# Moving two key steps, the turns and a value step of the sample ahead of prompt tile 1's heads, in a decoder layer's attention stage

## The chip, the core and the metric

The program runs on one core of one Trainium2 chip. The metric is the device time of one execution in microseconds, the median of the runs. TensorE (PE in the rows) does the matmuls and writes them to PSUM; VectorE (DVE), ScalarE (ACT) and GpSimd (POOL) work on what lies in PSUM and SBUF; SyncE (SP) issues DMA transfers, and so does GpSimd here. Each engine works through its own queue in order, and engines wait for each other by semaphores.

## What is computed

One inference step of a hybrid decoder layer for a prompt of 512 tokens and a sample group of 8 sequences with 4 new tokens each, all in float32. It projects the input, runs a state-space mixer and a sparse attention side by side, mixes both, attends to a memory of 256 tokens, and ends with an expert layer that picks 16 of 16384 experts per head. The change lies in the sparse attention:

```python
def sparse_attend(q, k_sel, v_sel, valid, bias):
    logits = jnp.einsum('bthd,btkhd->bthk', q, k_sel).astype(jnp.float32) * (ATT_HEAD_DIM ** -0.5)
    logits = logits + jnp.moveaxis(bias, -1, 2).astype(jnp.float32)
    logits = jnp.where(valid[:, :, None, :], logits, -jnp.inf)
    p = jax.nn.softmax(logits, axis=-1).astype(v_sel.dtype)
    return jnp.einsum('bthk,btkhd->bthd', p, v_sel)
```

For the prompt each query attends to its best 128 keys, by an index score, of the keys up to its own position. For the sample each query attends to its best 256 of 2048 cached keys and the new ones; the cache lies in pages of 128 keys that a page table names. The kernel computes the logits of all keys and masks those that were not picked.

## The kernel before

`stage_attention` is one stage between two barriers of all engines. It does two things at once, interleaved by hand.

**The prompt** is done in four tiles of 128 queries, `attend(t)` for t = 0 to 3, with (t + 1) * 128 keys each. Of its 8 heads two make a pair. Per head TensorE computes the logits (`qk`, L1082), VectorE adds bias and mask (L1454 to L1458), ScalarE takes the exponential (L1301), TensorE turns the probabilities (`turn`, L1093), ScalarE copies them out (`spread`, L1310), and TensorE multiplies with the values (`pv`, L1100). The queries of the next pair are issued inside the current one. When all heads are done, VectorE scales the result into `att` (L1471), and TensorE turns it (`turn_out`, L1125). The argument `between` of `attend` names the sample's steps that stand behind each pair.

**The sample** is done in two halves of four sequences, g = 0 and 1. `k_step(i)`, i = 0 to 15, computes the logits of 256 cached keys for the four sequences of half i // 8 (L1186); the last two steps of a half start with bias matmuls (L1179), and the very last one ends with the new keys (L1193, L1196). ScalarE copies the logits out (`logits`, L1345 to L1352). `sample_masks(g)` spreads the mask over the rows with matmuls (L1219), and VectorE puts it on the logits (L1530); ScalarE takes one large exponential (`sample_exp`, L1357). `sample_turn(g)` turns the probabilities (L1232, copied out by ScalarE at L1367 and L1371), and `v_step(i)`, i = 0 to 15, multiplies them with 256 cached values (L1245).

**The pages** of keys and values pass through one ring of 12 slots, `kv_first` and `kv_rest` (the latter in the tile `kidx`). A slot holds two pages of one sequence, and a step of the sample uses four slots, so the ring holds three steps. SyncE loads the even units and GpSimd the odd ones (`load_units`, L1056), in the order of the 16 key steps and then the 16 value steps, and each load waits until the step three before its own has been computed:

```python
                if n >= KV_RING:
                    eng.wait_ge(*used((n - KV_RING) // HB))
```

The order on each engine is the order in which the code is written. `sample_turn(0)` waits until the logits of all 16 key steps have been copied out, as its PSUM banks 5 and 6 are those of the key steps. A value step has its own bank, 7 for the first half.

The functions with their lines:

Of the kernel before, what the change touches and what calls it, by code (L numbers as in the profile page):

```python
# [959 lines left out]
def stage_attention(c):  # L960
# [15 lines left out]
    with ExitStack() as es:  # L976
# [54 lines left out]
        def arrived(n):  # L1031

            return kv_in[n % KV_RING], 16 * UP * (n // KV_RING + 1)

        def unit(kind, i, b):

            return (kind * 2 * NST + i) * HB + b
# [24 lines left out]
        with nc.Block() as block:  # L1062
# [14 lines left out]
            def _(pe):  # L1077
# [7 lines left out]
                def attend(t, between):  # L1085

                    def turn(h):
                        n = t * H + h
                        pe.wait_ge(s["exp"], n + 1)
                        if n >= 2:  # L1090
                            pe.wait_ge(s["pt"], n - 1)
                        for k in range(t + 1):
                            ins = nc.tensor.transpose(bank[2 + h % 2][:, k * P:(k + 1) * P],  # L1093
                                                      E[:, h % 2, k * P:(k + 1) * P], c.ident[:])
                        ins.then_inc(s["tr_mm"], 1)

                    def pv(h):
                        pe.wait_ge(s["pt"], t * H + h + 1)
                        for k in range(t + 1):
                            ins = nc.tensor.matmul(bank[4][:, h * HD:(h + 1) * HD], PT[:, h % 2, k],  # L1100
                                                   c.v[:, k, h * HD:(h + 1) * HD], start=k == 0, stop=k == t)
                        ins.then_inc(s["pv_mm"], 1)

                    if t:
                        qk(t, 0)
                        qk(t, 1)
                        pe.wait_ge(s["attT"], t)
                        pe.wait_ge(z["masked"], NKC + 1)
                    for pair in range(4):
                        turn(2 * pair)  # L1110
                        if pair < 3:
                            qk(t, 2 * pair + 2)
                            qk(t, 2 * pair + 3)
                        turn(2 * pair + 1)
                        pv(2 * pair)
                        pv(2 * pair + 1)
                        for step, i in between.get(pair, ()):
                            step(i)
# [48 lines left out]
                def k_step(i):  # L1167

                    g, q = i // NST, i % NST
                    m = g * (NST + 1) + q  # L1170
                    if i == 0:
                        pe.wait_ge(z["qblk"], 1)
                        pe.wait_ge(z["sc_past"], 1)
                        pe.wait_ge(z["sc_new"], 1)
                    if m >= 2:
                        pe.wait_ge(z["logit"], m - 1)
                    near = q - (NST - 2)
                    if near >= 0:
                        nc.tensor.matmul(bank[5 + m % 2][:, 0:KS], RB[:].rearrange("k b h t -> k (b h t)"),  # L1179
                                         oh[:, near * KS:(near + 1) * KS], start=True, stop=False)  # L1180
                    for b in range(HB):
                        pe.wait_ge(*arrived(unit(0, i, b)))
                    for k in range(4):
                        for b in range(HB):
                            kk = slot(unit(0, i, b)).rearrange("p (j k n) -> p k j n", j=UP, k=4)
                            ins = nc.tensor.matmul(bank[5 + m % 2][b * HT:(b + 1) * HT, 0:KS],  # L1186
                                                   Q[:, g, k, b].rearrange("p h t -> p (h t)"), kk[:, k],
                                                   start=k == 0 and near < 0, stop=k == 3)
                    ins.then_inc(z["log_mm"], 1)
                    if q == NST - 1:  # L1190
                        m += 1
                        pe.wait_ge(z["logit"], m - 1)
                        nc.tensor.matmul(bank[5 + m % 2][:, 0:NS], RB[:].rearrange("k b h t -> k (b h t)"),  # L1193
                                         oh[:, 512:PART], start=True, stop=False)
                        for k in range(4):
                            ins = nc.tensor.matmul(bank[5 + m % 2][:, 0:NS],  # L1196
                                                   Q[:, g, k].rearrange("p b h t -> p (b h t)"), c.kT[:, k, SEQ:NT],
                                                   start=False, stop=k == 3)
                        ins.then_inc(z["log_mm"], 1)
# [7 lines left out]
                def sample_masks(g):  # L1207
                    pe.wait_ge(z["mask"], 1)
                    pe.wait_ge(z["logit"], (g + 1) * (NST + 1))
                    if g == 0:  # L1210
                        pe.wait_ge(s["pt"], H)
                    else:
                        pe.wait_ge(z["pt"], 5)
                    for q in range(NKC + 1):
                        n, part = g * (NKC + 1) + q, min(q, NKC - 1)
                        if n >= 2:
                            pe.wait_ge(z["masked"], n - (q > 0))
                        w, at = (512, 0) if q < NKC else (NS, 512)
                        nc.tensor.matmul(bank[((7, 3), (6, 5))[g][q % 2]][:, 0:w], exp_rows[part * NS:(part + 1) * NS, g],  # L1219
                                         mskS[part * NS:(part + 1) * NS, at:at + w], start=True,  # L1220
                                         stop=True).then_inc(z["mask_mm"], 1)
# [32 lines left out]
                def sample_out(g):  # L1254
                    pe.wait_ge(z["om"], g + 1)
                    for k in range(4):
# [14 lines left out]
                k_step(12)  # L1271
                sample_limits()
                k_step(13)
                sample_masks(0)
                k_step(14)
                turn_out(0)
                attend(1, {0: ((k_step, 15), (sample_turn, 0), (v_step, 0)), 1: ((sample_masks, 1), (v_step, 1)),
                           2: ((v_step, 2),), 3: ((v_step, 3),)})
                turn_out(1)
                attend(2, {0: ((v_step, 4),), 1: ((v_step, 5),), 2: ((v_step, 6),), 3: ((v_step, 7),)})  # L1280
                turn_out(2)
# [10 lines left out]
            def _(act):  # L1292
# [46 lines left out]
                def logits(i):  # L1339
                    g, q = i // NST, i % NST  # L1340
                    m = g * (NST + 1) + q
                    act.wait_ge(z["log_mm"], m + 1)
                    dst = LS[:, g, q * KS:(q + 1) * KS]
                    if q < NST - 2:
                        nc.scalar.activation(dst, bank[5 + m % 2][:, 0:KS], ACT.Identity,  # L1345
                                             bias=farb[:, 0:1]).then_inc(z["logit"], 1)
                    else:
                        nc.scalar.activation(dst, bank[5 + m % 2][:, 0:KS], ACT.Copy).then_inc(z["logit"], 1)
                    if q == NST - 1:
                        m += 1  # L1350
                        act.wait_ge(z["log_mm"], m + 1)
                        nc.scalar.activation(LS[:, g, PAST:NKEY], bank[5 + m % 2][:, 0:NS],  # L1352
                                             ACT.Copy).then_inc(z["logit"], 1)
# [6 lines left out]
                def sample_turn(g):  # L1360
                    if g:
                        act.wait_ge(z["pv_mm"], g)
                    for q in range(5):
                        n = 5 * g + q
                        act.wait_ge(z["tr_mm"], n + 1)
                        if q < 4:
                            nc.scalar.activation(PTS[:, 4 * q:4 * q + 4],  # L1367
                                                 bank[5 + n % 2][:].rearrange("p (k r) -> p k r", k=4),
                                                 ACT.Copy).then_inc(z["pt"], 1)
                        else:  # L1370
                            nc.scalar.activation(PTS[0:NS, NPAGE], bank[5 + n % 2][0:NS, 0:P],  # L1371
                                                 ACT.Copy).then_inc(z["pt"], 1)
# [9 lines left out]
                for i in range(4):  # L1382
                    logits(i)
                attend(0, {0: ((logits, 4), (logits, 5)), 1: ((logits, 6), (logits, 7)),
                           2: ((logits, 8), (logits, 9), (logits, 10))})
                for i in range(11, 14):
                    logits(i)
                sample_exp(0)
                logits(14)
                turn_out(0)  # L1390
                attend(1, {0: ((logits, 15), (sample_turn, 0)), 2: ((sample_exp, 1),)})
                turn_out(1)
                attend(2)
                turn_out(2)
# [1790 lines left out]
```

## Time and profile before

| | us |
|---|---|
| median of 3 runs | 2160.57 (2160.51 to 2166.61) |
| the profiled execution's own time | 2160.03 |
| its span, first to last instruction | 2158.3 |
| TensorE busy | 1983.3 (92%) |
| VectorE busy | 1591.0 (74%) |
| ScalarE busy | 846.3 (39%) |
| GpSimd busy | 581.5 (27%) |

The attention stage lies at about 384 to 595 us of the span. All times in the rows count from the start of the span. A timeline row gives the start and the length of a run of equal instructions on one engine; the length of a row of several instructions holds the short gaps in it. PE is the row of the matmuls, SPq that of the DMAs which SyncE issues. In brackets stands how long the engine had been idle before, and what ended the wait. A window row gives start and end, the length, then the busy us and the instructions of PE, PEld (weight loads), DVE, ACT and POOL, the granted clock of TensorE as a share of 2.4 GHz, the mean busy share of the 16 DMA engines, and what they moved in GB/s. The landing row is that of the slots in the tile `kidx`: us from issue to landing of one DMA, shortest, median and longest.

### The profile page before, as it was taken

Reading aid. Unit: us, or ns where it says so; the run is one execution under the profiler, and the core shown is the slowest. Engines: PE = TensorE matmul, PEld = TensorE weight load, DVE = VectorE, ACT = ScalarE, POOL = GpSimd, SP = SyncE. Lnnn points to the kernel's source line nnn. Section 1 sums busy time; section 2 is a strip of 40 time slices with the busy share of each in tenths; the row PEclk is TensorE's granted clock in tenths of the full one; section 3 lists DMA queues with packets and bytes.
Section 4 is the critical chain, followed back from the end, with each engine's and each line's share of the span. In section 5 each row is a group of like instructions: output and inputs, shape, how many; then the busy total and the mean of one; then the engine's idle time right before and its main releaser. Section 6 shows DMA issues by size and latency. Waiting matters only on the chain.

```text
span 2158.3 us, 32256 instructions
## 1 busy us (share of the span) xinstructions
PE 1983.3 (92%) x10400; PEld 1611.5 (75%) x10400; DVE 1591.0 (74%) x3167; ACT 846.3 (39%) x1721; POOL 581.5 (27%) x601
## 2 busy tenths in 40 slices
PE   8998998678879889999999899998969999999996
PEld 6774666334445558889999899998967888888885
DVE  4564265865323436889999989998958998988998
ACT  1232021223202321134777577667823333333331
POOL 1000133332200000002311222225635554544440
PEclk9998899878989999999999999999989999999998
DMA  6333232997750421448888899899999999999993
GB/s 218 77 73 125 83 102 80 362 361 268 280 235 3 154 71 59 135 129 265 312 268 261 277 300 312 260 315 382 392 353 393 398 404 380 387 387 388 381 385 134
DMA packets 240017, 547.45 MB, mean 254 GB/s; under 512 B 22350, under 2 KB 122511, under 8 KB 238474
## 3 DMA queue, kind: packets, MB, share of 16 engines
q1 hardware_dynamic: 179066, 337.23, 45.2%
q0 software_dynamic: 60816, 208.55, 26.5%
q8 instruction: 68, 1.11, 0.2%
q14 instruction: 67, 0.55, 0.1%
HBM read 485.08 MB, written 60.02 MB: 253 GB/s over the span
## 4 chain that ended last, share of the span: by engine, by line
PE 41%; DVE 12%; DMA 4%; issue 3%; ACT 2%; SPq 1%; DVEq 0%; ACTq 0%; POOLq 0%
PE psum L2933 22%; PE psum L2686 11%; PE psum L2206 5%; DVE u_gather L2580 3%; DMA u_raw<-in_uT 3%; PE psum L2702 2%; DVE uL L2332 1%; DVE hT L2612 1%; DMA S<-activation_table 1%; PE psum L2197 1%; SPq L2458 1%; DVE eq L2116 0%; DVE eq L2113 0%; ACT hT L2547 0%; DVE mv L1565 0%
## 5 line engine op out<-in xcount | busy, mean ns | idle before, releaser
L2322 POOL DMA_INDIRECT u_gather<-in_u_rows,gather_ids x160 | 194.3, 1214 | 804.1 <-DVE dots L2580 468.9
L2686 PE MATMUL psum<-hH,uH 128*128 128x384 f32 x1024 | 354.0, 346 | 6.2 <-DVE uL L2332 6.2
L2686 PE MATMUL psum<-hL,uH 128*128 128x384 f32 x1024 | 345.5, 337 | 0.0
L2686 PE MATMUL psum<-hH,uL 128*128 128x384 f32 x1024 | 345.2, 337 | 0.0
L2933 PE MATMUL psum<-vH,wH 128*128 128x512 f32 x768 | 301.3, 392 | 20.7 <-DVE wL L2877 20.7
L2933 PE MATMUL psum<-vH,wL 128*128 128x512 f32 x768 | 300.6, 391 | 0.0
L2933 PE MATMUL psum<-vL,wH 128*128 128x512 f32 x768 | 300.2, 391 | 0.0
L2795 POOL DMA_INDIRECT v_gather<-in_v_rows,idx_now x160 | 230.4, 1440 | 259.2 <-DVE y_sample L2884 160.1
L2580 DVE CUSTOM_DVE_ANT_0 u_gather<-u_gather,h 128x1024 f32<-128x1024 f32 x160 | 195.4, 1221 | 15.8 <-DMA u_gather<-in_u_rows,gather_ids 11.0
L2686 PEld LDWEIGHTS psum<-hH,uH 128*128 128x128 f32 x1024 | 194.6, 190 | 8.3 <-DVE uL L2332 8.1
L2686 PEld LDWEIGHTS psum<-hL,uH 128*128 128x128 f32 x1024 | 194.6, 190 | 0.0
L2686 PEld LDWEIGHTS psum<-hH,uL 128*128 128x128 f32 x1024 | 194.2, 190 | 0.0
L2933 PEld LDWEIGHTS psum<-vH,wH 128*128 128x128 f32 x768 | 145.2, 189 | 53.1 <-DVE wL L2877 21.9
L2884 DVE SCALAR_TENSOR_TENSOR y_first<-v_gather,w_now,y_first 128x1024 f32<-128x1024 f32 x128 | 164.1, 1282 | 10.4 <-DVE w_now L2899 6.5
L2332 DVE TENSOR_TENSOR uL<-u_raw,uH 128x1024 fp32r<-128x1024 f32 x128 | 156.4, 1225 | 16.9 <-ACT uH L2500 4.8
L2500 ACT ACTIVATE uH<-u_raw 128x1024 fp32r<-128x1024 f32 x125 | 131.9, 1055 | 93.9 <-DMA u_raw<-in_uT 93.9
L2933 PEld LDWEIGHTS psum<-vL,wH 128*128 128x128 f32 x768 | 145.2, 189 | 30.4
L2933 PEld LDWEIGHTS psum<-vH,wL 128*128 128x128 f32 x768 | 145.3, 189 | 30.1
L328 PE MATMUL psum<-xT,wblk 128*128 128x272 f32 x640 | 153.5, 402 | 4.1 <-ACT convin_p L585 3.3
L328 PEld LDWEIGHTS psum<-xT,wblk 128*128 128x128 f32 x640 | 124.0, 195 | 34.5 <-issue 8.1
L2831 ACT ACTIVATE vH<-S 128x1024 fp32r<-128x1024 f32 x64 | 67.9, 1062 | 170.4 <-PE psum L2933 121.3
L2831 ACT ACTIVATE vH<-v_rest 128x1024 fp32r<-128x1024 f32 x64 | 68.0, 1062 | 151.0 <-PE psum L2933 149.3
(532 smaller groups left out, 3310.5 us busy)
## 6 DMA issues: line engine op xcount, KB each, us to landing
u_raw<-in_uT SPq DMA_DIRECT2D x128, 512.0 KB, 5.4
S<-in_v_rows SPq DMA_DIRECT2D x64, 512.0 KB, 12.2
v_rest<-in_v_rows SPq DMA_DIRECT2D x64, 512.0 KB, 6.7
activation_table<-acts SPq DMA_DIRECT2D x128, 192.0 KB, 4.9
gate_table<-Gtile SPq DMA_DIRECT2D x48, 512.0 KB, 6.6
S<-gate_table SPq DMA_DIRECT2D x16, 768.0 KB, 7.4
S<-activation_table SPq DMA_DIRECT2D x16, 768.0 KB, 13.0
G_rest<-gate_table SPq DMA_DIRECT2D x16, 768.0 KB, 8.3
```

The costliest lines, as they stand in the source:

```text
L328: ins = nc.tensor.matmul(dst[:, 0:HALF], wblk[:, i % RING, k], xT[:, k, q * HALF:(q + 1) * HALF], start=k == 0, stop=k == KD - 1)
L2206: ins = nc.tensor.matmul(c.pair(j % 2)[:, q], wq[:, j % RING, k], c.hT[:, k, q * HALF:(q + 1) * HALF], start=k == 0, stop=k == KD - 1)
L2322: c.nc.gpsimd.indirect_dma_start(c.ug[:, k % RG], None, c.A["u_rows"].rearrange("j i d -> (j i) d"), bass.IndirectOffsetOnAxis(ap=c.ids[:, ...
L2332: c.nc.vector.tensor_tensor(c.uL[:, n % RU], c.u[:, n % RAW], c.uH[:, n % RU].bitcast(F32), ALU.subtract).then_inc(c.u_split, 1)
L2500: nc.scalar.activation(uH[:, n % RU], u[:, n % RAW], ACT.Copy).then_inc(u_hi, 1)
L2580: V.tensor_tensor_reduce(out=c.ug[:, k % RG], in0=c.ug[:, k % RG], in1=c.h[:, STILE if s == GS else 0], scale=1.0, scalar=0.0, op0=ALU.mul ...
L2686: ins = nc.tensor.matmul(column[n % 4][:, 0:ND], w[:, n % RU, d], x[:, d], start=m == 0, stop=m == len(parts) - 1)
L2702: ins = nc.tensor.matmul(bank[2 + n % RB].rearrange("p (j t) -> p t j", t=UNIT)[:, q], hot[:, n % RH, q], hot[:, n % RH, UNIT + q], start= ...
L2795: nc.gpsimd.indirect_dma_start(vg[:, s], None, v_table, bass.IndirectOffsetOnAxis(ap=idx[:, p, s:s + 1], axis=0)).then_inc(vg_in[s], 16)
L2831: nc.scalar.activation(vH[:, j], v[j], ACT.Copy).then_inc(v_hi, 1)
L2884: V.scalar_tensor_tensor(dst[:], vg[:, s], wnow[:, p, s:s + 1], dst[:], ALU.mult, ALU.add).then_inc(done, 1)
L2933: ins = nc.tensor.matmul(bank[2 * t + q], w[:, j, t * P:(t + 1) * P], x[:, j, q * 512:(q + 1) * 512], start=n == 0 and m == 0, stop=n == N ...
```

## The change

On TensorE, key step 14 now stands ahead of the masks of the sample's first half instead of behind them; key step 15, the turns of the first half and value step 0 stand ahead of prompt tile 1's heads instead of behind its first pair. Value steps 1, 2 and 3 move up to pairs 0, 1 and 2 of tile 1, and behind pair 3 nothing is left. On ScalarE the copies follow the same order.

```diff
--- before.py
+++ after.py
@@ -1271,11 +1271,13 @@
                 k_step(12)
                 sample_limits()
                 k_step(13)
+                k_step(14)
                 sample_masks(0)
-                k_step(14)
+                k_step(15)
                 turn_out(0)
-                attend(1, {0: ((k_step, 15), (sample_turn, 0), (v_step, 0)), 1: ((sample_masks, 1), (v_step, 1)),
-                           2: ((v_step, 2),), 3: ((v_step, 3),)})
+                sample_turn(0)
+                v_step(0)
+                attend(1, {0: ((v_step, 1),), 1: ((sample_masks, 1), (v_step, 2)), 2: ((v_step, 3),)})
                 turn_out(1)
                 attend(2, {0: ((v_step, 4),), 1: ((v_step, 5),), 2: ((v_step, 6),), 3: ((v_step, 7),)})
                 turn_out(2)
@@ -1383,12 +1385,13 @@
                     logits(i)
                 attend(0, {0: ((logits, 4), (logits, 5)), 1: ((logits, 6), (logits, 7)),
                            2: ((logits, 8), (logits, 9), (logits, 10))})
-                for i in range(11, 14):
+                for i in range(11, 15):
                     logits(i)
                 sample_exp(0)
-                logits(14)
+                logits(15)
                 turn_out(0)
-                attend(1, {0: ((logits, 15), (sample_turn, 0)), 2: ((sample_exp, 1),)})
+                sample_turn(0)
+                attend(1, {2: ((sample_exp, 1),)})
                 turn_out(1)
                 attend(2)
                 turn_out(2)
```

TensorE, from the sample's limits to where the heads of tile 1 begin. L1179 and L1186 are a key step, L1219 the masks, L1125 the output's turn of tile 0; `kidx` and `kv_first` are the ring's slots:

```order
 L1204 MATMUL psum<-cntS,att_const 128x1
 L1186 MATMUL psum<-kidx,Qblk 32x256 x16
+L1179 MATMUL psum<-att_const,RB 128x256
+L1186 MATMUL psum<-kidx,Qblk 32x256 x16
 L1219 MATMUL psum<-mskS,att_const 128x512 x4
 L1219 MATMUL psum<-mskS,att_const 128x32
 L1179 MATMUL psum<-att_const,RB 128x256
-L1186 MATMUL psum<-kidx,Qblk 32x256 x16
+L1186 MATMUL psum<-kv_first,Qblk 32x256 x16
+L1193 MATMUL psum<-att_const,RB 128x32
+L1196 MATMUL psum<-kT,Qblk 128x32 x4
 L1125 MATMUL psum<-ident,att 128x128 x4
```

Both last key steps have gone around: 14 stands ahead of the masks, and 15 directly behind them and ahead of L1125.

TensorE, the second half of tile 1, from the last mask matmul of the sample's second half to the last pair. L1093, L1082 and L1100 are the heads, L1245 the value steps:

```order
 L1219 MATMUL psum<-mskS,att_const 128x32
-L1245 MATMUL psum<-kidx,PTS 32x512 x8
+L1245 MATMUL psum<-kv_first,PTS 32x512 x8
 L1093 MATMUL psum<-ident,probs 128x128 x2
 L1082 MATMUL psum<-kT,qT 128x256 x2
 L1093 MATMUL psum<-ident,probs 128x128 x2
 L1100 MATMUL psum<-v,probsT 128x64 x4
-L1245 MATMUL psum<-kv_first,PTS 32x512 x8
+L1245 MATMUL psum<-kidx,PTS 32x512 x8
 L1093 MATMUL psum<-ident,probs 128x128 x4
 L1100 MATMUL psum<-v,probsT 128x64 x4
-L1245 MATMUL psum<-kidx,PTS 32x512 x8
```

Each pair is followed by the value step after the one it had, and the one behind the last pair is gone.

ScalarE, from the first half's exponential on, before. L1348 and L1352 are logits of key steps, L1325 the output of tile 0, L1301 and L1310 the heads of tile 1, L1367 and L1371 the turned probabilities of the sample:

```order
L1357 ACTIVATE logitsS,denS<-logitsS,ngm 128x2080
L1348 ACTIVATE logitsS<-psum 128x256
L1325 ACTIVATE mixedT<-psum 128x4x128
L1301 ACTIVATE probs,den<-logits,mx 128x256 x2
L1310 ACTIVATE probsT<-psum 128x256 x2
L1348 ACTIVATE logitsS<-psum 128x256
L1352 ACTIVATE logitsS<-psum 128x32
L1367 ACTIVATE PTS<-psum 128x512 x4
L1371 ACTIVATE PTS<-psum 32x128
L1301 ACTIVATE probs,den<-logits,mx 128x256 x2
L1310 ACTIVATE probsT<-psum 128x256 x2
```

And ScalarE in the changed kernel, where the lines are two higher:

```order
L1359 ACTIVATE logitsS,denS<-logitsS,ngm 128x2080
L1350 ACTIVATE logitsS<-psum 128x256
L1354 ACTIVATE logitsS<-psum 128x32
L1327 ACTIVATE mixedT<-psum 128x4x128
L1369 ACTIVATE PTS<-psum 128x512 x4
L1373 ACTIVATE PTS<-psum 32x128
L1303 ACTIVATE probs,den<-logits,mx 128x256 x2
L1312 ACTIVATE probsT<-psum 128x256 x2
L1303 ACTIVATE probs,den<-logits,mx 128x256 x2
L1312 ACTIVATE probsT<-psum 128x256 x2
L1303 ACTIVATE probs,den<-logits,mx 128x256 x2
```

The last key step's logits and the five copies of the turns stand ahead of the first exponentials of tile 1.

## Rows read from the trace of the kernel before

**Rows 1.** Windows of the attention stage and of what follows

```profile
430.00:514.00 84.00, 67.27 (x502) 33.82 (x502) 48.33 (x131) 21.41 (x57) 26.59 (x50) 0.78 0.86 314
514.00:595.00 81.00, 66.08 (x444) 34.95 (x441) 36.34 (x91) 24.89 (x58) 22.45 (x42) 0.91 0.79 288
595.00:760.00 165.00, 144.09 (x680) 90.20 (x684) 61.37 (x102) 38.21 (x83) 0.00 (x0) 0.94 0.33 129
```

**Rows 2.** Timeline, 456 to 490 us: start, length, engine, line, operation, idle before

```profile
456.18 1.93 PE L1186 MATMUL psum<-kv_first,Qblk 128*32 128x256 f32 x32 [1.76 <-DMA kv_first<-in_kT_pages]
...
462.44 3.64 PE L1186 MATMUL psum<-kidx,Qblk 128*32 128x256 f32 x32 [3.79 <-DMA kidx<-in_kT_pages]
...
466.01 2.08 PE L1219 MATMUL psum<-mskS,att_const 32*128 32x512 f32 x4
...
472.51 1.22 PE L1179 MATMUL psum<-att_const,RB 128*128 128x256 f32 x2
...
473.15 2.03 ACT L1357 ACTIVATE logitsS<-logitsS,ngm 128x2080 f32<-128x2080 f32 x1 [6.54 <-DVE ngm L1533]
...
473.66 3.64 PE L1186 MATMUL psum<-kidx,Qblk 128*32 128x256 f32 x32
...
477.23 1.01 PE L1125 MATMUL psum<-ident,att 128*128 128x128 f32 x4
...
478.17 0.70 PE L1082 MATMUL psum<-kT,qT 64*128 64x256 f32 x4
...
480.75 0.41 PE L1093 MATMUL psum<-ident,probs 128*128 128x128 f32 x2 [1.87 <-ACT probs L1301]
...
485.14 3.44 PE L1186 MATMUL psum<-kv_first,Qblk 128*32 128x256 f32 x32
...
488.75 1.06 PE L1196 MATMUL psum<-kT,Qblk 128*128 128x32 f32 x8
```

**Rows 3.** Timeline, 490 to 515 us

```profile
490.19 1.07 PE L1232 MATMUL psum<-ident,logitsS 128*128 128x128 f32 x8 [0.38 <-ACT logitsS L1352]
...
493.49 1.92 PE L1245 MATMUL psum<-kidx,PTS 128*32 128x512 f32 x16 [0.36 <-ACT PTS L1371]
...
497.85 1.13 PE L1219 MATMUL psum<-mskS,att_const 32*128 32x512 f32 x4
...
502.45 3.32 PE L1245 MATMUL psum<-kidx,PTS 128*32 128x512 f32 x16
...
511.02 1.15 PE L1100 MATMUL psum<-v,probsT 128*128 128x64 f32 x8
...
512.10 1.92 PE L1245 MATMUL psum<-kidx,PTS 128*32 128x512 f32 x16
...
512.26 0.69 DVE L1471 TENSOR_TENSOR att<-psum,rden 128x512 f32<-128x512 f32 x1 [0.32 <-PE psum L1100]
...
513.95 0.66 PE L1125 MATMUL psum<-ident,att 128*128 128x128 f32 x4
```

**Rows 4.** Page loads: SyncE's issues, landing times at 448 to 500 us, two windows

```profile
450.36 8.50 SPq L1056 DMA_DIRECT2D kidx<-in_kT_pages  x8
...
DMA to landing us min/median/max: 2.7/5.5/9.8
...
460.00:464.00 4.00, 1.56 (x16) 0.92 (x20) 3.40 (x7) 0.00 (x0) 1.89 (x4) 0.62 1.05 391
...
504.00:508.00 4.00, 3.92 (x28) 1.79 (x20) 1.08 (x4) 1.21 (x3) 0.54 (x1) 0.84 0.08 18
```

**Rows 5.** Timeline, tile 2 of the prompt, and the stage's last value step

```profile
520.29 2.66 PE L1100 MATMUL psum<-v,probsT 128*128 128x64 f32 x12
...
522.88 3.34 PE L1245 MATMUL psum<-kidx,PTS 128*32 128x512 f32 x16
...
527.86 1.62 PE L1100 MATMUL psum<-v,probsT 128*128 128x64 f32 x12
...
587.50 3.46 PE L1245 MATMUL psum<-kidx,PTS 128*32 128x512 f32 x16 [3.26 <-DMA kidx<-in_v_pages]
```

## The prediction

> **What bounds the kernel now.** I read the windows of the attention stage first, then its timeline in order of time. The reader is to see three stretches in the windows [rows 1]: 430 to 514 us, where the change lies; 514 to 595 us, the rest of the stage; and what follows behind the stage's barrier. In the first, TensorE is busy 67.3 of 84 us at a mean granted clock of 0.78 and the DMA engines have a share of 0.86, so neither is full: the stage is a chain that hands over between TensorE, VectorE, ScalarE and the pages that arrive.
>
> The stage has a natural point of comparison, the start of turn_out(1) at 513.95 us [rows 3]. Everything that the change reorders lies ahead of it, and everything behind it is the same code in the same order. The step behind which the reordering starts is k_step(13), whose matmuls run from 462.44 us for 3.64 us, to 466.08 us [rows 2]. So the old stretch is 513.95 - 466.08 = 47.9 us, and the forecast is the length of the new one.
>
> Who is waited for in that stretch? The waiting steps of the sample (key steps, masks, turns, value steps) and the heads of tile 1 all stand in one queue on TensorE, and the timeline shows hardly a hole in it: 1.87 us ahead of the first turn of tile 1 at 480.75 us, 0.38 us ahead of the sample's turns at 490.19 us, and under a microsecond between parts of the masks [rows 2, 3]. VectorE and ScalarE show long idle times there, but those wait for TensorE. Idle time of ScalarE ahead of a key step's logits is therefore no prize.
>
> The DMA engines are the other candidate. They move 391 GB/s at 460 to 464 us and only 18 GB/s at 504 to 508 us [rows 4]: the ring of 12 slots, three steps deep, is full and nobody frees a slot. It looks like a loss. But the value steps that follow do not find their pages late: the value step of 512.10 us starts with no wait for DMA, and so does that of 522.88 us [rows 3, 5]. The pages are waited for again only by the last two value steps, 3.26 us at 587.50 us [rows 5], whose slots come free when the steps of tile 3's heads have run, long behind the change. An earlier load in tile 1 is thus a transfer that nobody was waiting for.
>
> **The change part by part.** Nothing is added or removed; the same matmuls stand in another order on TensorE, and on ScalarE the two copies of key step 15's logits and the five of the turns move ahead of tile 1's first pair of heads. VectorE's order, and that of both load queues, is unchanged. I walk down the new TensorE queue from 466.08 us.
>
> (a) k_step(14) ahead of the masks. It starts with the two bias matmuls, 1.22 us in the row of 472.51 us [rows 2], which wait for no page, so TensorE wants its pages at 467.3 us. Before, they were wanted at 473.66 us and were there [rows 2], so the trace only bounds their landing. SyncE's eight page loads for steps 13 and 14 were issued from 450.36 us for 8.50 us, to 458.86 us; page loads of this period take 2.7 to 9.8 us to land, median 5.5 [rows 4]. That is 461.6 to 468.7 us, 464.4 by the median. GpSimd issues the other half of the pages beside it; if it ends a microsecond later, they land up to about 470 us. The wait is 0 to 2.5 us. I take 0, since the median lies three microseconds ahead of the need. The masks run 6.50 us as before (466.01 to 472.51 us) but 4.9 us later, and the exponential of the sample's first half behind them with it. Nobody but sample_turn(0) wants that, and it now has k_step(15) and turn_out(0) in between: 3.44 us from 485.14 us, with its bias matmuls 1.2, its new-key part 1.2 and turn_out(0) 1.0, together 6.8 us [rows 2], against the 2.03 us of the exponential at 473.15 us, 2.7 with the handover ahead of it. Cost 0; without that cover it would be those 2.7 us.
>
> (b) k_step(15), turn_out(0), sample_turn(0), v_step(0) in a row. turn_out(0) (1.01 us) now stands between the last key step and the sample's turns, so the 0.38 us wait for the last logits ahead of 490.19 us goes: -0.4 us. The turns (490.19 to 493.49 us, 3.30) and the value step (1.92) keep their lengths [rows 3]. The pages of v_step(0) are loaded as soon as k_step(13) has run, at 466.1 us, as before; they are wanted at about 488 us, so they are there.
>
> (c) The heads of tile 1. Their first pair still finds its logits unready: the query matmuls stand directly ahead of the turn, 478.17 to 480.75 us, and 1.87 us of that is a hole [rows 2]. It stays. Before, pair 1 came after key step 15, the sample's turns and a value step, and its exponentials stood behind all that on ScalarE. Now the queries of pair 1 run inside pair 0, and the rest of that pair and v_step(1), 1.92 us or more, lie between them and their turn, as much as the 2.58 us that the first pair's took from query to turn. The masks of the second half keep their place behind pair 1 and their 4.6 us (497.85 to 502.45 us). The large exponential of the second half still stands behind pair 2, and the value step there (now number 3) covers it as number 2 did. Change 0.
>
> (d) The end of tile 1. Before, the value step of 512.10 us ran 1.92 us behind the last pair, while VectorE made `att` from 512.26 for 0.69 us; turn_out(1) followed at 513.95 us with no wait of its own [rows 3]. Now nothing stands there. The last pair's matmuls end at 511.02 + 1.15 = 512.17 us; att is done at 512.95 us, and with a handover of 0.1 to 0.2 turn_out(1) could start at 513.1. The value step's own time is only moved, but this wait of 513.1 - 512.17 = 0.9 to 1.0 us is laid open: +1.0 us.
>
> (e) The loads. The pages of v_step(1), (2), (3), (4) wait for k_step(14), k_step(15), v_step(0), v_step(1), which run at about 471, 483, 490 and 498 us instead of 477.3, 488.6, 495.4 and 505.8 [rows 2, 3]. SyncE and GpSimd both wait for these steps in ring order, so each of their queues moves 4 to 8 us ahead. Worth 0, by the paragraph above; their cover is the 8 us and more that each now lies ready.
>
> (f) The clock. TensorE has two levels, 1.2 and 2.4 GHz, and they show in the rows: a key step takes 1.93 us at 456.18 us and 3.64 us at 462.44 and 473.66 us; a value step 1.92 us, but 3.32 us at 502.45 and 3.34 us at 522.88 us; masks 6.5 us for the first half against 4.6 us for the second [rows 2, 3, 5]. I take the same number of steps at the lower level as before: the two key steps, the first masks, and one value step behind the second masks. This is the weakest term. Its bounds are from the same rows: if all of that rose, 1.7 (k_step(14)) + 1.5 (k_step(15)) + 1.9 (masks) + 1.4 (value step) = -6.5 us; if two more value steps and one set of masks fell, 1.4 + 1.4 + 1.9 = +4.7 us.
>
> Sum: 0 - 0.4 + 0 + 1.0 + 0 = +0.6 us on the profiled execution. What surrounds its span is 1.7 us (2160.03 against 2158.3), and its time lies 0.54 us below the median of the runs, 2160.57. So 2160.03 + 0.6 = 2160.6, and with 0.5 for the median about 2161.1 us.
>
> TensorE's clock followed idle time in the rows: the key step of 462.44 us ran at the lower level behind a wait of 3.79 us for its pages [rows 2]. By this rule, the trace agrees: the Trainium skill, "TensorE: Matmul & The Clock Gate", "HAM oscillation — how this bites in real kernels", says that a matmul loop broken up by waits for data is put back to the half clock. Taken alone it speaks for the change, since more steps follow each other closely ahead of 490 us, and by it one or two of them would run at the higher level; that is the first rival.
>
> Tile 1's heads lose a filler behind the last pair, and the hole of 1.0 us in (d) is what they get. The Trainium skill, "Perfetto Trace Analysis", "Optimization Strategy", advises interleaving regimes with different bounds, and this change interleaves less; by that rule the sum would be the +1.0 without the -0.4, a difference below what can be told.
>
> **The rivals.** First, the clock rises. From 462.44 us TensorE would now work through two key steps and the bias matmuls without a hole of a microsecond. If that lifts k_step(15) and the masks, -1.5 - 1.9 = -3.4, with +0.6 it is -2.8: 2157.8 us. If everything in (f) rises, 2154.6. For it: the queue is denser between 466 and 490 us. Against it: k_step(13) and the first mask matmuls behind it were dense too, and stayed low.
>
> Second, slower: the clock in tile 2. The new hole ahead of turn_out(1) adds to the 2.6 us one that follows the first query matmuls of each tile. There pair 0 already ran low, 12 value-side matmuls in 2.66 us at 520.29 us against 1.62 us at 527.86 us, and v_step(4) 3.34 against 1.92 [rows 5]. If the low level held on for the other three pairs of tile 2, each costs 1.04 + 1.42 = 2.5 us, together 7.4: with +0.6, 2169.1 us. With one pair it is 2163.6, and it passes 0.3% only from the third. Against it: nothing in the order of tile 2 changes, and its pairs 1 to 3 are dense.
>
> Third, the pages of k_step(14) are late. Then the masks, and all behind, wait up to 2.5 us: 2163.6 us, and k_step(14) frees its slots less early than meant. For it, landing times reach 9.8 us when the DMA engines run at 391 GB/s [rows 4].
>
> Fourth, it does what it aims at by bandwidth: the idle DMA time is won back and the stage ends earlier. A page step is 2.1 MB, 5.4 us at 391 GB/s; one step less on the path would give 2155.7 us. It needs the value steps of tile 2 or 3 to be waiting for pages, and the rows show them not waiting.
>
> **How the numbers follow.** The forecast has 0.60, the risen clock 0.20, the lower clock 0.07, late pages 0.09, the bandwidth 0.04. A measurement of this kernel can tell about 0.3%, 6.5 us, from no change. The forecast and late pages lie within that altogether, and all but 0.03 of the risen clock; of the lower clock some 0.03 is beyond it, of the bandwidth nearly nothing. With a little for what the rest of the program does at another phase, that gives 0.05 faster, 0.91 same, 0.04 slower. The range reaches down to most of the risen clock, 2156.0 us, and up to the late pages with one more pair at the lower clock, 2163.6 + 2.5, cut to 2166.0 us.
>
> **What would show it.** In the profile after: k_step(14) right behind k_step(13) with a wait for DMA of under a microsecond; turn_out(1) with a wait of about 1 us for VectorE's att, starting at 513 to 516 us; the stretch from there to the barrier as long as before; the last value step waiting for its pages as before, at about 588 us. DMA bandwidth should be high at 478 to 500 us and fall to nothing somewhere before 514 us, as the ring is full. It is wrong if turn_out(1) starts more than 3 us off, if a value step of tile 2 was waiting for pages after all, or if the time moves behind the barrier.

## The result and the profile after

| | median us | lowest to highest | runs |
|---|---|---|---|
| kernel before | 2162.61 | 2155.74 to 2169.53 | 20 |
| changed kernel | 2166.72 | 2163.00 to 2176.93 | 20 |

The ratio is 1.0025, with a 95% interval of 1.0013 to 1.0037: 0.25% slower, some 5 us. The forecast was +0.6 us and 2161.1 us, with a range up to 2166.0; the median lies 0.7 us above the range. Some 2.0 us of the distance to the forecast are not the change's: the forecast started from the first three runs of the kernel before, with a median of 2160.57 us, and 20 runs have 2162.61. On that base the forecast would have read 2163.1 us and its upper end 2168.0, and the median would lie inside. The loss itself, 4.1 us between the two medians, is seven times what was forecast.

In the timeline of the changed kernel TensorE reads, from key step 13 to the output turn of tile 1:

```profile
461.29 2.64 PE L1186 MATMUL psum<-kidx,Qblk 128*32 128x256 f32 x32 [2.00 <-DMA kidx<-in_kT_pages]
463.87 1.22 PE L1179 MATMUL psum<-att_const,RB 128*128 128x256 f32 x2
466.25 3.36 PE L1186 MATMUL psum<-kidx,Qblk 128*32 128x256 f32 x32 [1.16 <-DMA kidx<-in_kT_pages]
469.54 1.13 PE L1219 MATMUL psum<-mskS,att_const 32*128 32x512 f32 x4
...
475.43 3.64 PE L1186 MATMUL psum<-kv_first,Qblk 128*32 128x256 f32 x32
...
484.18 1.92 PE L1245 MATMUL psum<-kidx,PTS 128*32 128x512 f32 x16 [0.36 <-ACT PTS L1373]
...
488.60 0.41 PE L1093 MATMUL psum<-ident,probs 128*128 128x128 f32 x2 [1.87 <-ACT probs L1303]
...
491.74 3.64 PE L1245 MATMUL psum<-kidx,PTS 128*32 128x512 f32 x16
...
502.70 3.08 PE L1245 MATMUL psum<-kv_first,PTS 128*32 128x512 f32 x16
...
513.47 1.06 PE L1125 MATMUL psum<-ident,att 128*128 128x128 f32 x4 [0.84 <-DVE att L1474]
```

These rows answer to [rows 2, 3]. Key step 14 (466.25 us) now waits 1.16 us for its pages, where it had waited for nothing. Two value steps, at 491.74 and 502.70 us, run at the lower clock where one did. The 0.84 us ahead of the output turn is the hole that was forecast. The stretch from key step 13's end (463.87 us, where the bias matmuls begin) to the output turn is 49.6 us, against 47.9. The output turn starts at 513.47 us, inside the forecast 513 to 516 us, but by luck: key step 13 ended 2.1 us earlier in this profile than in the one before. The stage's last value step waits for its pages as before, 3.26 us there and 3.33 here:

```profile
588.33 3.37 PE L1245 MATMUL psum<-kidx,PTS 128*32 128x512 f32 x16 [3.33 <-DMA kidx<-in_v_pages]
```

The windows beside [rows 1]:

```profile
430.00:514.00 84.00, 67.39 (x471) 34.73 (x471) 46.47 (x125) 21.16 (x56) 27.34 (x51) 0.74 0.90 330
514.00:595.00 81.00, 67.65 (x440) 35.54 (x438) 36.33 (x91) 24.68 (x58) 20.39 (x38) 0.88 0.72 261
```

The granted clock is lower in both, 0.74 and 0.88 against 0.78 and 0.91. Yet the next stage's first matmul starts only 1.0 us later (600.9 against 599.9 us), while the spans differ by 6.3 us (2164.6 against 2158.3). Most of that opens up between 1048 and 1590 us, in code that the change doesn't touch. A pair of single profiles therefore points at the wrong place. A second profile of the kernel before has a span of 2150.3 us, 8 us shorter than the first, and most of that difference lies inside the attention stage. So the experiments are read by medians of several runs, and by one stretch compared over many profiles.

### The profile page after: what moved, and what is told of

Same layout as the page of the kernel before. It is cut to its first block, busy times and chain, and to the rows that moved or that the text cites. A ratio compares the mean times of both kernels' runs of the same rounds, so it can differ in the third digit from the quotient of the medians.

```text
span 2164.6 us, 32256 instructions
## 1 busy us (share of the span) xinstructions
PE 1990.6 (92%) x10400; PEld 1617.6 (75%) x10400; DVE 1589.3 (73%) x3167; ACT 847.3 (39%) x1721; POOL 582.8 (27%) x601
## 4 chain that ended last, share of the span: by engine, by line
PE 37%; DVE 16%; issue 5%; DMA 4%; ACT 2%; SPq 1%; DVEq 0%; ACTq 0%; POOLq 0%
PE psum L2936 22%; PE psum L2689 7%; PE psum L2209 5%; DVE u_gather L2583 4%; DVE uL L2335 2%; DVE hT L2615 2%; PE psum L2705 1%; DMA u_raw<-in_uT 1%; DMA u_gather<-in_u_rows,gather_ids 1%; DMA S<-activation_table 1%; PE psum L2200 1%; DVE eq L2119 1%; SPq L2461 1%; DVE eq L2116 1%; DVE vecs L2120 1%
## 5 line engine op out<-in xcount | busy, mean ns | idle before, releaser
L2936 PEld LDWEIGHTS psum<-vH,wH 128*128 128x128 f32 x768 | 145.1, 189 | 52.4 <-DVE wL L2880 21.5
L2705 PE MATMUL psum<-hT 128*128 128x128 f32 x768 | 103.7, 282 | 25.8 <-ACT hT L2550 25.6
```

The costliest lines, as they stand in the source:

```text
L2705: ins = nc.tensor.matmul(bank[2 + n % RB].rearrange("p (j t) -> p t j", t=UNIT)[:, q], hot[:, n % RH, q], hot[:, n % RH, UNIT + q], start= ...
L2936: ins = nc.tensor.matmul(bank[2 * t + q], w[:, j, t * P:(t + 1) * P], x[:, j, q * 512:(q + 1) * 512], start=n == 0 and m == 0, stop=n == N ...
```

## The experiments

**The same two kernels again.** No edit.

> The kernel before under another name. All theories: ratio 1.000 to the kernel before; what its interval and its second profile leave open is the noise that the others are read against. The place to read is the length of single stretches: from the end of key step 13 to the start of the output turn of tile 1 (47.9 us in the first profile), the attention stage as a whole (its end at 595 us), and the expert stages from 1048 to 1590 us, where the profiles of before and after differ by 5 us.

> The changed kernel again. Theory A (the cost is made in the attention stage): the stretch from key step 13's end to the output turn of tile 1 is again 1.5 to 4 us longer than before, about 49.6 us, and the rest of the program, stage by stage, differs from the kernel before by less than its own scatter; total +3 to +6 us. Theory B (the cost is made behind the barrier, through the time at which the later stages start): the attention stage again gives +1 us or less, and 1048 to 1590 us is again some 5 us longer than before. Theory C (scatter): the total is within 2 us of before.

The kernel before under its other name: 2162.87 us against 2162.34, ratio 0.9999 (0.9981 to 1.0016). The changed kernel: 2168.40 us, ratio 1.0019 (1.0001 to 1.0036), so the loss repeats. Its second profile shows the first part of the theory much larger, a wait of 4.04 us for the pages and the masks at the lower level behind it:

```profile
462.17 1.93 PE L1186 MATMUL psum<-kidx,Qblk 128*32 128x256 f32 x32 [0.27 <-DMA kidx<-in_kT_pages]
...
468.76 3.64 PE L1186 MATMUL psum<-kidx,Qblk 128*32 128x256 f32 x32 [4.04 <-DMA kidx<-in_kT_pages]
472.34 2.08 PE L1219 MATMUL psum<-mskS,att_const 32*128 32x512 f32 x4
```

**One half of the change at a time.**

Key step 14 alone, on TensorE, with its logits on ScalarE:

```diff
                 k_step(13)
+                k_step(14)
                 sample_masks(0)
-                k_step(14)
                 turn_out(0)
```

The rest alone, against the kernel before:

```diff
                 sample_masks(0)
                 k_step(14)
+                k_step(15)
                 turn_out(0)
-                attend(1, {0: ((k_step, 15), (sample_turn, 0), (v_step, 0)), 1: ((sample_masks, 1), (v_step, 1)),
-                           2: ((v_step, 2),), 3: ((v_step, 3),)})
+                sample_turn(0)
+                v_step(0)
+                attend(1, {0: ((v_step, 1),), 1: ((sample_masks, 1), (v_step, 2)), 2: ((v_step, 3),)})
```

> Only key step 14 (and its logits on ScalarE) goes ahead of the masks of the first half; key step 15, the turns and the value steps stand as in the kernel before. Theory A, part 1: the wait for the pages of key step 14 of 1 to 2 us in front of the masks is paid here, +1 to +2 us. The forecast's terms: 0. Theory B or C: no wait, or one that is given back; 0.

> Key step 14 stays behind the masks; key step 15, the turns and value step 0 stand ahead of tile 1's heads, value steps 1, 2 and 3 behind pairs 0, 1 and 2. Theory A, part 2: the bare 0.9 us ahead of the output turn of tile 1 and one more value step at the lower clock (1.2 to 1.7 us), +2 to +3 us. The forecast's terms: +0.6. Theory B: the total moves by what the later stages make of the shift, in either direction.

Key step 14 alone: 2167.13 us, ratio 1.0009 (0.9989 to 1.0029), so its median is 4.8 us above before, its ratio stands for 1.9, and its interval includes no change. Its profile has a wait of 3.26 us. The rest alone: 2162.77 us, ratio 0.9996 (0.9978 to 1.0015). I had expected 1 to 2 us of the first and 2 to 3 us of the second, and the medians say the reverse of that: nearly all of the loss is with key step 14. But the whole kernels scatter too widely to close it.

**No wait for key step 14's pages, and the reverse.**

`k14_resident` is the changed kernel with the keys of step 14 read from a tile that lies in SBUF already, so that it waits for no page; its logits are therefore not the right ones. In `k_step`, and in `load_units`, where the slot's next load waits for the old one:

```diff
-                    for b in range(HB):
-                        pe.wait_ge(*arrived(unit(0, i, b)))
+                    if i != 14:
+                        for b in range(HB):
+                            pe.wait_ge(*arrived(unit(0, i, b)))
...
+                            if i == 14:
+                                kk = T[:, 0:4]
...
+                    if (n - KV_RING) // HB == 14:
+                        eng.wait_ge(*arrived(n - KV_RING))
```

`both_ahead` is the changed kernel with both key steps ahead of the masks:

```diff
                 k_step(14)
+                k_step(15)
                 sample_masks(0)
-                k_step(15)
```

> The changed kernel, but key step 14 does not wait for its pages: its matmuls, as many and as large, read the bias tile that lies in SBUF, and only the load that overwrites its slots waits for them. The logits of 256 cached keys of the second half are therefore not the reference's. Theory A1 (the wait for the pages, 1.2, 4.0 and 3.3 us in three profiles, and what hangs on it): no wait ahead of key step 14, the stretch from key step 13's end to the output turn of tile 1 falls to about 46 us from 49.6 and 55.9, and the total comes back by 3 to 6 us, to within 0.1% of before. Theory A2 (the moved steps of tile 1, the bare 0.84 us, the clock there): the total stays at +4 to +6 us.

> The changed kernel with key step 15 ahead of the masks too, so that nothing lies in the wait for either step's pages. Theory A1: the pages of step 15 land some 5 us behind those of step 14, and the step itself takes 1.9 to 3.6 us, so 2 to 4 us more of waiting than the changed kernel; total +6 to +10 us against before. Theory A2: as the changed kernel, +4 to +6.

Both key steps ahead of the masks: 2173.29 us, ratio 1.0046 (1.0031 to 1.0061), twice the loss, with waits of 1.37 us for step 14 and 2.98 us for step 15. Not all of that is pages: with key step 15 gone from between the masks and the turns, the turns also wait 1.92 us for the large exponential.

```profile
489.42 4.00 PE L1232 MATMUL psum<-ident,logitsS 128*128 128x128 f32 x17 [1.92 <-ACT logitsS L1359]
```

Without the wait: 2167.89 us, ratio 1.0025 (1.0012 to 1.0038). The total did not come back, against my expectation of a return to within 0.1%, though the profile's first stretch was only 43.4 us long. So the stage was timed by itself, which settles where the wait costs within the stage, but not this result for the whole kernel.

**The program cut off behind the attention stage.** Each kernel ends with `c.reset_semaphores()` and `return` behind `stage_attention(c)`, so it leaves out all later stages and their outputs.

> The kernel before, cut off behind the attention stage: the later stages are left out, so its time is that of the projections, the state-space mixer and the attention alone, about 597 us. It is the base for the other cut kernels of this call, which are compared with it run by run. Its scatter shows how much of the spread of the whole kernel (2155 to 2170 us) is made up to the end of the attention stage.

> The changed kernel, cut off in the same way. Theory A (the cost is made in the attention stage): the difference to t_before is that of the whole kernels, +4 to +6 us. Theory B (it is made behind the barrier): +2 us or less.

> Cut off in the same way; only key step 15, the turns and the value steps are moved, key step 14 stays behind the masks. In the profiles the part from the output turn of tile 1 to the end is 87 to 88 us wherever no value step stands behind pair 3, against 83 to 86 where one does, with the first pair of tile 2 at the lower clock. Theory A2 (that hole and its clock): +2 to +3 us. If only the pages of key step 14 matter: 0.

> Cut off in the same way; only key step 14 goes ahead of the masks. Theory A1 (the wait for its pages, 1.2 to 4.0 us, and the lower clock behind it): +2 to +5 us, in a first part of about 52 us against 45. If the cost lies in tile 1's order alone: 0.

| cut kernel | median us | lowest to highest | runs |
|---|---|---|---|
| before | 594.16 | 592.25 to 598.17 | 5 |
| changed | 601.84 | 595.90 to 608.55 | 5 |
| key step 15 and the rest only | 595.23 | 592.25 to 599.71 | 5 |
| key step 14 only | 601.33 | 592.65 to 605.11 | 6 |

The attention stage makes a loss of 7.7 us, no less than the whole kernel's, so no later stage is needed to explain it. Moving key step 14 alone gives 7.2 us and the rest alone 1.1. These programs scatter by 1 to 2%, and the ranges of the two that move key step 14 reach down into that of the kernel before. Without the slowest run of the changed kernel and the slowest three of key step 14 alone, their medians are 601.2 and 600.3 us, a loss of 7.0 and 6.1 us, which reads the same.

The next four ran together on another chip, where the cut kernel before takes 4.0 us more, so they are compared among themselves; the cut changed kernel did not run there. `t_v_back` is the changed kernel with a value step back behind the last pair of tile 1, `t_res_vback` the same without the wait at key step 14:

```diff
-                attend(1, {0: ((v_step, 1),), 1: ((sample_masks, 1), (v_step, 2)), 2: ((v_step, 3),)})
+                attend(1, {0: ((v_step, 1),), 1: ((sample_masks, 1),), 2: ((v_step, 2),), 3: ((v_step, 3),)})
```

> The cut kernel before once more, as the base of this call: about 594 us.

> The changed order, cut off behind the attention stage; key step 14 reads the bias tile and does not wait for its pages (so its logits are not the reference's). The whole kernel in this form stayed at +5 us, in one profile with a first part of 43.5 us, which speaks for opposite answers. Theory A1 (the wait and the lower clock behind it): 595 to 597 us, as the cut kernel with key step 14 left behind the masks, 595.2. If not the wait but the order itself costs: 601 to 602, as the cut changed kernel.

> The changed order, cut off, with value steps 2 and 3 behind pairs 2 and 3 of tile 1 instead of pairs 1 and 2, so that one stands ahead of the output turn again. The bare 0.84 us there goes; if the lower clock in tile 2's first pair comes from that hole, 1 to 3 us more. Theory A1 says that most of the cost stays: 599 to 601 us. Theory A2: 595 us.

> Both: no wait for the pages of key step 14 (its logits are not the reference's) and a value step ahead of the output turn of tile 1. If these two make up the whole cost: 592 to 595 us, at or below the cut kernel before.

| cut kernel | median us | lowest to highest | runs |
|---|---|---|---|
| before | 598.12 | 594.92 to 602.34 | 5 |
| changed, no wait at key step 14 | 601.09 | 595.35 to 602.89 | 5 |
| changed, value step 3 back behind pair 3 | 604.81 | 602.58 to 605.94 | 5 |
| both | 597.97 | 594.84 to 602.26 | 5 |

With the value steps in the same place, taking the wait away is worth 604.81 - 597.97 = 6.8 us, and the two ranges do not touch, though by 0.3 us only. Together the two edits bring the stage back to its base. The hole ahead of the output turn is not settled: putting a value step there gives 3.1 us without the wait, in ranges that overlap, and 6.7 us remain with it. The timeline of TensorE in the cut kernel without the wait shows where a part of its remaining 3.0 us is: step 14 (468.16 us) starts at once, and the pages of step 15 are then late.

```profile
468.16 1.93 PE L1191 MATMUL psum<-Tbias,Qblk 128*32 128x256 f32 x32
...
477.02 3.64 PE L1191 MATMUL psum<-kv_first,Qblk 128*32 128x256 f32 x32 [1.17 <-DMA kv_first<-in_kT_pages]
```

Why the whole kernel without the wait measured some 5 us above its base stays open: the 3.0 us of the stage are the most that is accounted for, and they themselves lie in ranges that overlap.

**Filling the holes instead.**

`early_qk` is the kernel before with the first query matmuls of a tile issued earlier, those of tile 1 ahead of key step 14, of tile 2 ahead of value step 3, of tile 3 ahead of the turns of the sample's second half, so that the exponentials of the first pair are waited for less:

```diff
                     if t:
-                        qk(t, 0)
-                        qk(t, 1)
                         pe.wait_ge(s["attT"], t)
...
                 sample_masks(0)
+                qk(1, 0)
+                qk(1, 1)
                 k_step(14)
...
-                           2: ((v_step, 2),), 3: ((v_step, 3),)})
+                           2: ((v_step, 2),), 3: ((qk, 2, 0), (qk, 2, 1), (v_step, 3))})
...
                 turn_out(2)
+                qk(3, 0)
+                qk(3, 1)
                 sample_turn(1)
```

`after_qk` does the same on the changed order, with one move more: the output turn of tile 0 goes between key steps 13 and 14, together with the queries of tile 1, and so fills a part of the wait for key step 14's pages.

> The kernel before, with the first two query matmuls of tiles 1, 2 and 3 issued earlier: ahead of key step 14, ahead of value step 3, and ahead of the second half's turns. The holes of 1.87, 2.55 and 2.92 us ahead of the first turn of each tile are then filled. If TensorE's queue sets this stage: -5 to -7 us. If page loads or VectorE set it: 0 to -2 us.

> The changed kernel, with the output turn of tile 0 and the first query matmuls of tile 1 between key steps 13 and 14, and those of tile 2 behind pair 3 and of tile 3 ahead of the second half's turns. Theory A1: the wait for the pages of key step 14 shrinks by the 1.4 us of what is put into it, and with the holes filled the total is -4 to -6 us from the changed kernel, about level with before and some 4 us slower than early_qk. Theory A2: -7 us from the changed kernel and level with early_qk.

The kernel before with early queries takes 2153.66 us (2142.62 to 2155.91), ratio 0.9950 (0.9930 to 0.9971), and beats both kernels. On the changed order it is 2155.95 us, ratio 0.9967 (0.9948 to 0.9985), with a wait of 1.90 us left at key step 14. Both gained more than was expected: `early_qk` 8.8 us against 5 to 7, and `after_qk` 11 to 12 us on the changed kernel's two medians against 4 to 7. The two differ by 2.3 us, with intervals that overlap, so they do not tell the theories apart. In the profile of `early_qk` the holes of 1.87, 2.55 and 2.92 us have become 1.37, 1.48 and none, as its timeline shows:

```profile
477.13 0.41 PE L1093 MATMUL psum<-ident,probs 128*128 128x128 f32 x2 [1.37 <-ACT probs L1303]
...
510.35 0.52 PE L1093 MATMUL psum<-ident,probs 128*128 128x128 f32 x3 [1.48 <-ACT probs L1303]
...
544.90 0.66 PE L1093 MATMUL psum<-ident,probs 128*128 128x128 f32 x4
```

**One stretch over all profiles.** From key step 13's end to the output turn of tile 1, six profiles have key step 14 behind the masks (the kernel before and `rest_only`, whole and cut), and five have it ahead of them with its wait (the changed kernel twice, `k14_only` whole and cut, `t_v_back`). Two of each follow, each line the window of its stretch, and one of the changed order without the wait. The cut kernel before:

```profile
464.40:507.30 42.90, 37.59 (x250) 17.83 (x247) 16.92 (x54) 15.82 (x38) 13.64 (x26) 0.88 0.87 314
```

`rest_only`:

```profile
465.80:511.00 45.20, 39.43 (x251) 18.60 (x248) 16.93 (x54) 15.97 (x38) 14.48 (x27) 0.84 0.86 307
```

The changed kernel's second profile:

```profile
464.10:519.90 55.80, 45.91 (x247) 22.58 (x247) 17.05 (x55) 16.25 (x38) 14.94 (x29) 0.72 0.76 266
```

`k14_only`:

```profile
471.00:523.00 52.00, 43.35 (x251) 20.71 (x247) 16.91 (x54) 15.83 (x38) 13.68 (x26) 0.74 0.73 257
```

| key step 14 | lengths, us | mean | TensorE busy | idle |
|---|---|---|---|---|
| behind the masks | 47.9, 42.9, 42.9, 45.9, 45.2, 45.2 | 45.0 | 39.5 | 5.5 |
| ahead of them, waiting | 49.6, 55.8, 52.0, 50.6, 52.4 | 52.1 | 43.7 | 8.4 |

The two groups do not overlap. A profile of the cut changed kernel, of its slowest run, is not in the table; it has a wait of 1.70 us and 54.0 us in the stretch, 46.4 of them busy. The matmuls are the same in number and size (some records are missing from each), so of the 7.1 us, 2.9 are idle time, as much as the mean wait of 3.0 us, and 4.2 are the same matmuls taking longer: the mean granted clock is 0.77 to 0.88 in the first group and 0.72 to 0.77 in the second. A short key step 13 leaves more of the wait behind its end. Counted from its start instead, the means are 47.8 and 54.2 us, a difference of 6.4, and the groups still do not overlap (at most 51.5 and at least 52.2).

In the three profiles of the changed order without that wait the stretch is 43.4, 47.4 and 46.1 us, back in the first group, and TensorE is busy for 39.7 us on average, so the slower matmuls go with the wait. The first of them, `k14_resident`:

```profile
466.20:509.60 43.40, 37.64 (x247) 17.97 (x247) 16.93 (x54) 15.96 (x38) 13.87 (x26) 0.88 0.89 311
```

## Why the prediction was wrong, point by point

**(a) failed, and with it the sum.** It took the wait for key step 14's pages as 0 in a range of 0 to 2.5 us; the five profiles of the table show 1.16, 4.04, 3.26, 2.87 and 3.48 us, 2.96 on average. The error was in the row chosen. The median landing time of 5.5 us was over 448 to 500 us and over both queues, which takes in the value pages and a stretch of idle DMA engines, and "the trace only bounds their landing" was not so. In the same trace SyncE's four loads for step 14 were issued at 455.2 to 458.5 us and took a median of 8.8 us to land, and the last of them took 9.8. The issues, the landing times of 454 to 460 us and those of 458 to 459 us:

```profile
L1056 SPq DMA_DIRECT2D kidx<-in_kT_pages x4: 338/338/338, 455.2 to 458.5; - x4
kidx<-in_kT_pages SPq DMA_DIRECT2D x4, 256.0 KB, 8.8
kidx<-in_kT_pages SPq DMA_DIRECT2D x1, 256.0 KB, 9.8
```

The last page thus landed at about 458.5 + 9.8 = 468.3 us, 1.0 us after the 467.3 us at which TensorE would ask. The changed kernel's first profile bears this reading out: its last such load was issued at 456.9 us, took 9.1, and key step 14 started at 466.25. The starts of the key steps tell the same without the landing times. They were already paced by their pages: step 12 had waited 1.76 us and step 13 3.79 us [rows 2], and they started 6.26 us apart. In the five profiles step 14 started 5.0 to 6.6 us behind step 13, while step 13 itself took 1.9 us in four of them, and that makes the longer waits. The masks had been the work done inside that interval. Moving the key step past them took the filler out of the wait. This is shown for the attention stage; the whole kernel kept its loss of some 5 us when the wait was taken away, and that stays open.

**(f) failed as the larger part.** It kept the number of low steps the same. With the wait there are more of them, and 4.2 of the 7.1 us are the same matmuls at a lower clock. In the changed kernel's second profile the masks take 6.5 us and key step 15 3.64 us; in the second of the kernel before they take 4.4 and 1.93. That the low matmuls are the wait's doing rests on the groups of profiles above, where one kernel's own scatter (37.6 to 42.5 us busy) is larger than the difference of the means. The clock was named as the weakest term with a bound of +4.7 us, and late pages as a rival at 2163.6 us. What was missed is that they are one case and not two: in these profiles late pages and more of the lower clock come together. Both, in the sizes measured on the stretch, add 7.1 us, which is near the 7.7 us of the cut kernels and above the whole kernel's 4.1 and 6.1 us between medians.

**(b) held.** The sample's turns follow the output turn without a wait (0.38 us before), and the exponential was covered. Where it is not, with both key steps ahead of the masks, it costs 1.92 us; (a) had put that at 2.7.

**(c) held.** The hole ahead of the first turn of tile 1 is again 1.87 us.

**(d) held in size**, 0.84 us for 0.9 to 1.0. The second rival, that it also lowers the clock in tile 2, is excluded in its full size of 7.4 us by the rest alone, which has the same hole and costs 0.4 us in the whole kernel (interval up to 3.2) and 1.1 in the cut one; one pair at the lower clock, 2.5 us, is neither shown nor excluded. Its sum was also wrong: 2161.1 + 7.4 is 2168.5 us, and the 2169.1 counts the 0.6 twice.

**(e) held.** Earlier loads brought nothing: the last value step waits 3.33 us for its pages, as before. The later window moves 261 GB/s against 288 [rows 1]. The fourth rival, time won back by bandwidth, did not appear.

The rule of the Trainium skill that was set against the change, interleaving regimes with different bounds ("Perfetto Trace Analysis", "Optimization Strategy"), was weighed only at (d). It bears on (a), and there the trace agrees: masks, which wait for VectorE, between key steps, which wait for pages, were such an interleaving, and undoing it cost 7 us of the stage.

The range was too narrow at the top for the same reason, beside the base that was 2 us low: its upper end took late pages with no more than one pair (2.5 us) at the lower clock. Late pages with the whole bound of the clock term, 2163.6 + 4.7, would have reached 2168.3.

## What to carry to other kernels

Before a step is moved ahead of other work, take the landing time of its own loads from the trace, and look at how far apart its predecessors started, not at a median load: where they waited for data, as here, the next one is due about one interval later, and whatever lies between may be what hides that. Price a new wait on TensorE together with the clock behind it, in this stretch some 1.4 further microseconds for each one waited (4.2 for 2.9, between group means). Where single profiles of one kernel differ by more than the effect, cut the program behind the changed stage, and compare one stretch over several profiles.

## What was not expected of the hardware

The same matmuls in the same order of one stretch took 37.6 us of TensorE's time in one profile of the kernel before and 42.5 in another, at a granted clock of 0.88 and 0.77, without any edit. So one execution's level at a given step is not a property of the kernel; the spread of the whole kernel before goes along with it: in one set of 35 runs the mean granted clock was 0.953 in the shortest, 2154.8 us, and 0.945 in the longest, 2171.6 us.
